# Up-projection of a two-layer diffusion backbone: the next weight load enters the queue ahead of the modulation loads

### What does this kernel compute?

```python
D_MODEL = 2048; BATCH = 8; SEQ = 2048; DEPTH = 2; CTX_LEN = 256; FFN_DIM = 5632
...
def conv_glu(h, w_up, conv_w, conv_b, w_down):
    u = h @ w_up                                   # (B, T, 2*FFN_DIM)
    gate, val = u[..., :FFN_DIM], u[..., FFN_DIM:]
    return (jax.nn.gelu(dwconv3(gate, conv_w, conv_b)) * val) @ w_down
...
for i in range(DEPTH):
    last = i == DEPTH - 1
    mod_l = (silu_c @ w_mod[i] + b_mod[i]).reshape(b, N_MOD, 1, d)
    mod_c = (silu_cc @ w_mod[i] + b_mod[i]).reshape(N_MOD, d)
    ...
    h_l = modulate(x, g_pre_ffn[i], mod_l[:, 3], mod_l[:, 4])
    y_l = conv_glu(h_l, w_up[i], conv_w[i], conv_b[i], w_down[i])
    x = x + mod_l[:, 5] * rms_norm(y_l, g_post_ffn[i])
    if not last:
        h_c = modulate(xc, g_pre_ffn[i], mod_c[3], mod_c[4])
        y_c = conv_glu(h_c, w_up[i], conv_w[i], conv_b[i], w_down[i])
        xc = xc + mod_c[5] * rms_norm(y_c, g_post_ffn[i])
```

### What does the change do?

At the top of step `fc` the kernel now enters the load of step `fc + 1` (and, in step 0, the load of step 0 as well). The background items of step `fc` still come at its end. Buffers, sizes and the work of every engine are the same.

```diff
         it = 0
+
+        def load_wup(f):
+            DMA("pq", wb[f % 2][:, :, :, :], wup[l, f], [], [("wup", f % 2)])
+
         for fc in range(NFC):
             w = wb[fc % 2]
             wtok = ("wup", fc % 2)
-            DMA("pq", w[:, :, :, :], wup[l, fc], [], [wtok])
+            if fc == 0:
+                load_wup(0)
+            if fc + 1 < NFC:
+                load_wup(fc + 1)
             gb, vb, cbf, as_ = gbuf[fc % 2], vbuf[fc % 2], cbuf[fc % 2], ast[fc % 2]
```

### Where does the old version spend its time?

One profiled execution on the slowest core, in us unless ns is written; L12 is line 12 of the kernel. 1 busy time (PEld: TensorE's weight loads), 2 busy tenths in 40 slices (PEclk: granted clock), 3 DMA queues, 4 the chain that ended last, 5 costly groups with the idle time before them and its releaser, 6 DMA issues.

```text
span 8510.1 us, 96443 instructions; the slowest of 8 cores (8455.5 to 8510.1 us)
## 1 busy us (share of the span) xinstructions
PE 6452.0 (76%) x37748; PEld 3522.9 (41%) x37748; DVE 2017.9 (24%) x2405; ACT 2475.5 (29%) x4264; POOL 305.4 (4%) x373
## 2 busy tenths in 40 slices
PE   1388796858766767666978829879686999997886
PEld 1245333744333333333545414433473444444556
DVE  0242211332222222222021025311142333330110
ACT  2331574531111111111131323167452222221111
POOL 0000000110000000000000000000010000000000
PEclk9699897979888888888989969989898999998998
DMA  8832104443222232232667533210453222225766
GB/s 173 159 76 90 61 6 87 136 130 81 56 64 56 54 66 51 59 66 63 145 150 178 119 102 83 85 49 11 99 149 109 58 60 57 55 60 138 182 126 153
DMA packets 384125, 787.57 MB, mean 93 GB/s; under 512 B 53568, under 2 KB 294848, under 8 KB 345792
## 3 DMA queue, kind: packets, MB, share of 16 engines
q0 software_dynamic: 50688, 369.65, 24.4%
q1 hardware_dynamic: 332992, 411.75, 14.7%
HBM read 961.97 MB, written 189.01 MB: 135 GB/s over the span
## 4 chain that ended last, share of the span: by engine, by line
PE 65%; DMA 18%; ACT 6%; DVE 6%; issue 2%; POOL 2%; SPq 1%; DVEq 0%; ACTq 0%; POOLq 0%
PE psb L286 65%; DMA wup<-wup 6%; DVE xbo L300 2%; DMA ab<-ACTD 2%; DMA wm<-wmod 2%; DMA wdn<-wdn 2%; ACT hst L289 2%; POOL sqm L832 1%; ACT hstd L289 1%; DMA wo<-wout 1%; SPq L309 1%; DVE mixs L300 1%; DMA HT<-hstd 1%; ACT rs L289 1%; DMA wqkf<-wqkf 1%
## 5 line engine op out<-in xcount | busy, mean ns | idle before, releaser
L286 PE MATMUL psb<-hTu,wup 128*128 128x512 bf16 (+1 forms) x12672 | 2666.6, 374 | 701.5 <-DMA wup<-wup 597.5
L286 PEld LDWEIGHTS psb<-hTu,wup 128*128 128x128 bf16 x12672 | 1254.5, 99 | 2105.9 <-issue 805.5
L286 PE MATMUL psb<-ab,wdn 128*128 128x384 bf16 (+1 forms) x8448 | 1388.4, 326 | 220.9 <-DMA ab<-ACTD 191.1
L286 PEld LDWEIGHTS psb<-ab,wdn 128*128 128x128 bf16 x8448 | 844.0, 100 | 739.3 <-issue 284.8
L289 ACT ACTIVATE gbuf<-psb 128x512 f32<-128x512 f32 (+1 forms) x396 | 226.3, 571 | 2222.7 <-PE psb L286 2222.4
L303 DVE CAST vbuf<-psb 128x512 bf16<-128x512 f32 (+1 forms) x396 | 261.7, 661 | 2222.0 <-PE psb L286 2221.9
L289 ACT ACTIVATE pT<-psb 128x512 bf16<-128x512 f32 (+1 forms) x1168 | 625.9, 591 | 206.8 <-PE psb L286 155.0
L286 PE MATMUL psb<-hT,wqkf 128*128 128x512 bf16 (+1 forms) x2624 | 574.5, 374 | 110.4 <-DMA wqkf<-wqkf 58.9
L286 PE MATMUL psb<-yb,wo 128*128 128x256 bf16 x4352 | 525.2, 277 | 132.2 <-DMA yb<-YT 103.6
L286 PEld LDWEIGHTS psb<-yb,wo 128*128 128x128 bf16 x4352 | 432.1, 99 | 192.3 <-issue 135.7
L286 PE MATMUL psb<-pT,vt 128*128 128x512 bf16 (+1 forms) x1168 | 463.2, 397 | 56.9 <-ACT pT L289 53.6
(11 more groups left out here) (96 smaller groups left out, 3830.4 us busy)
## 6 DMA issues: line engine op xcount, KB each, us to landing
wdn<-wdn POOLq DMA_DIRECT2D x96, 1408.0 KB, 11.4
wup<-wup POOLq DMA_DIRECT2D x88, 1024.0 KB, 8.9
wm<-wmod POOLq DMA_DIRECT2D x48, 1024.0 KB, 12.3
wmU<-wmod POOLq DMA_DIRECT2D x48, 1024.0 KB, 8.4
ab<-ACTD SPq DMA_DIRECT2D x20, 2112.0 KB, 27.0
R<-xbo SPq DMA_DIRECT2D x17, 2048.0 KB, 8.8
xall<-R SPq DMA_DIRECT2D x5, 6144.0 KB, 36.3
ACTD<-ast SPq DMA_DIRECT2D x44, 576.0 KB, 3.5
```

The source lines that it names most:

```text
L286: return S.op("pe", lambda e: e.matmul(out, lhsT, rhs, start=start, stop=stop), r, w)
```

### How long did it take before?

| | us |
|---|---|
| median of 3 timed executions | 8931.81 |
| lowest, highest | 8535.05, 9354.95 |
| the profiled execution's own time | 8511.65 |
| its span, slowest core (7) | 8510.1 |
| spans of the 8 cores | 8455.5 to 8510.1 |
| TensorE busy | 6452.0 (76%) |
| ScalarE busy | 2475.5 (29%) |
| VectorE busy | 2017.9 (24%) |
| mean granted TensorE clock, cores | 0.884 to 0.890 |

### Faster or slower?

The edit saved 7.9% of the run time.

| | before | after |
|---|---|---|
| median of 4 timed executions, us | 8733.43 | 7854.15 |
| lowest, us | 8504.2 | 7831.8 |
| span of the profiled execution, slowest core, us | 8510.1 | 7830.3 |
| phase U of layer 0, first to last start of a weight matmul, us | 1918.3 to 3999.6 = 2081.3 | 1917.3 to 3324.0 = 1406.7 |
| phase U of layer 1, the same, us | 6478.0 to 7695.4 = 1217.4 | 5798.2 to 7014.9 = 1216.7 |

The ratio is 0.921, with a 95% interval of 0.9165 to 0.9254. In some executions of every kernel here the cores of one die or of both had a lower granted clock and took longer (8753.85 us is the highest of after); the two medians count them, the ratio leaves them out, and so do the times of the experiments, of which one execution each is left.

What follows compares the result with a forecast made beforehand. TensorE's waits for weights in layer 0's up-projection were taken to be the removable cost: 8511.65 - 597.5 (waits) - 80 (clock) + 20 (contention, leftover waits) = 7854 us; predicted 7860 us, range 7790 to 8250 us.

Steps and rivals of the forecast that it cites:

- The removed wait: Layer 0's up-projection: TensorE's idle time for its own weights, 597.5 us in 40 waits, all to go.
- The clock: Layer 0's up-projection: slow first matmuls after each gap reach layer 1's pace, 5632 wide ones 1214 us from 1295.6, about 80 us.
- Room for the transfers: Layer 0's up-projection: the worst step's three loads, 22 us, fit in about 32 us of matmuls, some 10 us to spare.
- The 20 us set aside for contention and leftover waits: Allowance added to the forecast time, against the gains, for new contention and leftover waits: 20 us.
- The main risk named: Layer 0's up-projection without gaps held at half clock: about 620 us more, time about 9130 us; slower by over 2% 0.01.

### Why was the prediction right?

The main cause, shown: in layer 0's up-projection each step's weight load stood in the GpSimd queue behind a modulation load that could not start until this step's last small matmuls had freed its buffer. TensorE stood still while its own weights were fetched, 597.5 us in 40 waits, and paid some 77 us more, because the first matmuls after each wait ran at the lower clock. With the load entered one step sooner both are gone: the phase went from 2081.3 to 1406.7 us and the kernel from 8510.1 to 7830.3 us in the profiled span, a ratio of 0.921.

Point by point:

- The removed wait was put at 597.5 us, read from the trace. After the change TensorE has no wait for `wup` left in the phase. That the wait hung on the modulation load's buffer, and not on too few weight buffers or on the weight load's place, is shown from two sides. With a third weight buffer and the old order the waits stayed (597.8 us, kernel 8537.09 us against 8494.7). With the old place of the weight loads and a fourth modulation buffer (held for two items instead of three) they vanished, and the kernel took 7826.71 us (again against 8494.7), its phase 1407.6 us.
- The clock was put at about 80 us more. Without the 597.5 us of waits the phase before had 2081.3 - 597.5 = 1483.8 us, against 1406.7 after: 77.1 us. On core 7, whose records are complete in both, the busy time of the matmuls of 512 columns fell by 71.3 us, from 1295.6 to 1224.3, where the prediction had 1214. The rows of TensorE's own weight loads (LDWEIGHTS, one for each matmul) show where it lay, in the kernel before, 2700 to 2706 us:

  ```profile
  2699.99 0.14 PEld L286 LDWEIGHTS psb<-hTu,wup 128*128 128x128 bf16 x2 [14.42 <-issue]
  2700.40 0.15 PEld L286 LDWEIGHTS psb<-hTu,wup 128*128 128x128 bf16 x1 [0.27 <-issue]
  ...
  2703.38 0.15 PEld L286 LDWEIGHTS psb<-hTu,wup 128*128 128x128 bf16 x1 [0.28 <-issue]
  2703.76 2.26 PEld L286 LDWEIGHTS psb<-hTu,wup 128*128 128x128 bf16 x11 [0.23 <-issue]
  ```

  TensorE had stood still for 14.37 us, the next nine or so came 0.43 us apart, and those from 2703.76 on about 0.215 us; the granted clock of that stretch of 500 us was 0.84. After the change the granted clock is 1.00, the 2.4 GHz level throughout, and the 160 matmuls of a step take 31.07 us instead of some 33. The Trainium skill, in "TensorE: Matmul & The Clock Gate", section "Wait — 56ns, not 53.3ns?", gives 426.7 ns between the starts of matmuls of 512 columns at 1.2 GHz and 215.7 ns at 2.4 GHz; the trace agrees with both, with 0.426 us as the mean from 2700.40 to 2703.38 and 400.00 us for 1855 matmuls, 0.2156 us each, in layer 1's up-projection.
- Room for the transfers: the three loads of the worst step, which has two modulation loads, were put at 22 us against 32 us of matmuls. The landing of `wup` has a median of 14.5 us and a longest of 21.3 us after the change, under the step of 31.9 us. The transfer engines are busy 0.44 of the time. The 20 us set aside for contention and leftover waits were not needed in this phase: its whole gain, 674.6 us, lies within 3 us of the 597.5 + 80 put on the plus side.
- Layer 1's up-projection was said not to change: 1217.4 us before, 1216.7 after.
- The main risk named, that TensorE would be denied its full clock once it ran without gaps, did not come up: the granted clock was 1.00 on all eight cores over 1000 us of back-to-back steps. Layer 1's windows before the change, 400.00 us busy of 400 at 1.00, were good evidence for it.

The sum of 7854 us (8511.65 - 597.5 - 80 + 20) started from the profiled execution; the median of the timed ones came out at 7854.15 us. That the two agree is luck: the four times were 7831.8, 7842.97, 7865.33 and 8753.85 us, and the median lies between the middle two. The execution to compare with is the profiled one, at 7831.8 us; it is 22 us below the sum, and 20 of these are the allowance for contention that was not used.

The bytes have a share in this that the prediction only touched. In a kernel with the order of before that loads only one sixteenth of each modulation block, 395.5 us of the 597.5 were left; the other 202 us came from the bytes. Making these loads small saved 177.6 us of the phase, changing the order 674.6.

### What carries over to other kernels?

Where loads share one queue that works in program order, look at what each load ahead of the urgent one waits for, not only at its size: a background load whose buffer is freed at the end of the step makes the loads behind it late, and a third buffer for the urgent stream did not help here (597.8 us of waits). Two cures are worth the same here: to enter the urgent load a step earlier, or to give the background stream one more buffer, so that each of its loads uses one that came free at least a step earlier. In the price of a short, regular stall of TensorE count the matmuls after it as well: 77 us on top of 597.5 here.

### What had not been expected of the hardware

A shorter gap did not cost less clock. The kernel with modulation loads of one sixteenth had 40 gaps as before, but of 9.9 us instead of 14.9. What the phase took beside its waits rose from 1483.8 to 1903.7 - 395.5 = 1508.2 us, that is from 77 to 101 us above the 1406.7 without gaps, or from 1.9 to 2.5 us for each gap. The cores agree: on the six with complete records in each run the busy time of the matmuls of 512 columns was 1289.3 to 1295.6 us before and 1315.7 to 1323.6 with the small loads, against 1224.0 to 1225.2 without gaps.

The steps one by one, from TensorE's timeline, show the same. The 160 matmuls of a step take 31.07 us without a gap.

| core, kernel | gaps of the group | mean gap, us | mean of the 160 matmuls behind it, us |
|---|---|---|---|
| 7, before | 35 | 14.10 | 32.98 |
| 7, before | 5 | 20.79 | 33.59 |
| 3, before | 35 | 14.22 | 32.92 |
| 3, before | 5 | 20.03 | 32.90 |
| 5, small modulation loads | 40 | 9.89 | 33.65 |
| 3, small modulation loads | 40 | 9.89 | 33.56 |

So between 9.5 and 22 us the cost of a gap, 1.8 to 2.6 us of slower matmuls, is not proportional to its length, and the shortest gaps cost no less than the longest. Why it was higher with the short gaps was not tested.
